# Head norm by pairs of heads with a power on GpSimd, own tokens in quarters, first loads on SyncE

### What is the reference?

```python
def reference(x, ...):
    h = rms_norm(x, norm1_w)
    g_q, g_k, g_v, g_r, g_low, s_q, s_k, s_v = split(h @ w_in)
    o_gla = gla_mixer(g_q, g_k, g_v, g_r, g_low, ...)   # 4 heads, dk 64, dv 128, gated linear attention
    o_swa = swa_sink_mixer(s_q, s_k, s_v, ...)          # 8 heads, window of 128, sinks, partial rotary
    x = x + concatenate([o_gla, o_swa]) @ w_out
    x = x + conv_ffn(rms_norm(x, norm2_w), ...)         # 1024 -> 2 x 2816, width 3, SiLU, -> 1024
    return rms_norm(x, final_norm_w)

# in gla_mixer, on each head's output o (128 wide):
    o = rms_norm(o, norm_w)
    return o * silu(r)
```

### Which lines change?

Own tokens come in four parts instead of two, each with its load, its h_hi, its square and its h_lo, and TensorE takes the first projection (`sk`) ahead of the mean square (`rstd`). SyncE issues the first loads of constants, columns and rows that GpSimd issued. The steps behind the state become items of `ORDER`, by pairs of heads, and stand among the window parts of the output projection (win2, win3) and the first state parts (part0, part1). The root is a power of -0.5 on GpSimd, on 64 partitions for each pair, without Ln, Exp and the Newton step. The other lists of `ORDER` are rearranged as well; that of SyncE and the ends of the others are shown.

```diff
+OWN_PARTS = 4
 ORDER = {
     "sp": """
-        own0 w_0 own1 w_1 w_2 wkl0 wkl1 w_3 w_4 wkl2 wkl3 w_5 wlow w_6 window masks w_7
+        own0 w_0 own1 own2 own3 w_1 consts wkl0 w_2 w_3 cols0a wkl1 cols0b w_4 rows0 wkl2 w2 cols1 wkl3 rows1
+        w_5 window masks wlow w_6 w_7
     "loads": """
-        params w2 consts pos cols0b cols0a cols1 rows1 rows0
+        params pos
     "pe": """
-        rstd sk sv sq0 Ka_0 sq1 rope_sq0 Kb_0 Ka_1 rcol rope_sq1 lowT_0 Kb_1 pre_0 sq2 lowT_1 rope_sk sq3 pre_1
+        sk rstd sv sq0 Ka_0 rcol sq1 rope_sq0 Kb_0 Ka_1 lowT_0 Kb_1 pre_0 sq2 lowT_1 sq3 pre_1 cum_0 low KXa_0
...
-        span8 KXc_13 KXa_13 KXb_13 KXd_13 vC pv2 S0 S1 intra1 intra0 win1 win0
+        KXc_13 KXb_13 span8 KXa_13 KXd_13 pv2 vC S0 S1 intra0 gla0 intra1 gla1 osum0 osum1 win0 win1 win2
+        spread0 spread1 win3 part0 part1
     "act": """
-        h0 w_0 square0 w2 square1 h1 w_1 sine w_2 cols_0 wkl0 rstd sk cols_1 wkl1 w_3 rows_0 wkl2 sq0 wkl3 w_4
+        h0 square0 w_0 h1 square1 h2 h3 square2 w_1 sk square3 w_2 wkl0 w_3 rstd wkl1 cols_0 sine wkl2 sq0 w2
...
-        pre_13 ghi_13 cum_13 sums w_18 w_19 pv2 mix S0 vC silu S1
+        turn21 cum_12 lowT_13 pre_13 ghi_13 cum_13 w_18 silu w_19 sums vC pv2 mix S0 w_20 w_21 osq0 S1 w_22 osq1
+        w_23 mixhi0 mixhi1
     "dve": """
-        h_lo0 tables w_0 rope h_lo1 w_1 rstd w_2 wkl0 cols_0 newton sv wkl1 w_3 cols_1 wkl2 sine wkl3 rope_sq0
+        h_lo0 w_0 h_lo1 h_lo2 h_lo3 w_1 rope rstd w_2 wkl0 wkl1 newton cols_0 sv w_3 wkl2 tables wkl3 cols_1 w_4
...
-        cum_12 span6 pre_13 glo_13 span7 cum_13 span8 sums mix w_18 w_19
+        rows_13 cum_12 span5 pre_13 glo_13 span6 cum_13 span7 span8 w_18 sums mix w_19 w_20 ogate0 w_21 ogate1
+        oms0 w_22 oms1 omix0 omixlo0 omix1 omixlo1 w_23

     def spread_bank(h):
-        return (r_ps, a_ps)[h % 2][:, 0:MIX]
+        return own[:, h, 0:MIX] if h < 2 else (r_ps, a_ps)[h % 2][:, 0:MIX]

 # GpSimd
+            for pair in range(2):
+                r = rows_of(pair)
+                pool.wait_ge(sem("o_ms"), pair + 1)
+                pool.tensor_tensor(rst[r, 0:MIX], msq[r, 0:MIX], nhalf[r, :].to_broadcast([DK, MIX]), ALU.pow
+                                   ).then_inc(sem("o_rstd"), 1)

 # TensorE
+                elif item in ("win2", "win3"):
+                    pe.wait_ge(sem("o_gated"), int(item[3]) + 1)
+                    project_out(int(item[3]), from_window)
+                elif item in ("part0", "part1"):
+                    project_out(int(item[4]), range(2))
+                elif item in ("gla0", "gla1"):
+                    pair = int(item[3])
+                    pe.wait_ge(sem("state"), 2 * pair + 2)
+                    pe.wait_ge(sem("q_from_state"), 1)
+                    for par in range(2):
+                        pe.matmul(head_bank(2 * pair + par), state[rows_of(par), pair, :], qb[rows_of(par), pair, :],
+                                  start=False, stop=True).then_inc(sem("gla_o"), 1)
+                elif item in ("osum0", "osum1"):
+                    pair = int(item[4])
+                    for h in (2 * pair, 2 * pair + 1):
+                        pe.wait_ge(sem("o_sq"), h + 1)
+                        last = pe.matmul(a_ps[32 * h:32 * h + 32, 0:MIX], ones[:, 0:32], onum[:, h, :], start=True, stop=True)
+                    last.then_inc(sem("o_sum"), 1)
+                elif item in ("spread0", "spread1"):
+                    pair = int(item[6])
+                    pe.wait_ge(sem("o_rstd"), pair + 1)
+                    pe.wait_ge(sem("o_gated"), 2 * pair + 2)
+                    pe.wait_ge(sem("state"), 4)
+                    for h in (2 * pair, 2 * pair + 1):
+                        pe.matmul(spread_bank(h), heads[64 * pair:64 * pair + 64, h, :], rst[64 * pair:64 * pair + 64, 0:MIX],
+                                  start=True, stop=True).then_inc(sem("o_spread"), 1)
...
+            pe.wait_ge(sem("mix_in"), GH)
+            for m in range(4, EARLY):
                 project_out(m, from_window)
             for m in range(KD):
...
+                ks = range(2, GH) if m < 2 else from_state if m < EARLY else [*from_window, *from_state]
+                project_out(m, ks).then_inc(sem("out_mm"), 1)

 # ScalarE
-            act.wait_ge(sem("o_ms"), 1)
-            did(act.activation(rst[:, 0:MIX], msq[:, 0:MIX], ACT.Ln))
-            act.activation(rst[:, 0:MIX], rst[:, 0:MIX], ACT.Exp, scale=-0.5).then_inc(sem("o_rst"), 1)

 # VectorE
-            dve.wait_ge(sem("o_rst"), 1)
-            sharpen(rst[:, 0:MIX], newton[:, 0:MIX], msq[:, 0:MIX])
-            dve.sem_inc(sem("o_rstd"), 1)
+                elif item.startswith("oms"):
+                    dve.wait_ge(sem("o_sum"), pair + 1)
+                    dve.tensor_scalar(msq[r, 0:MIX], a_ps[r, 0:MIX], 1.0 / DV, EPS, ALU.mult, ALU.add).then_inc(sem("o_ms"), 1)
```

More of the change, by code:

```diff
@@ L101 @@
 WINDOW_PARTS = ["0"] + [f"{t}{g}" for t in range(1, len(QTILES)) for g in range(KVH)]
+OWN_PARTS = 4
 FIRST = SH * HALO
-STATE = ["silu", "intra0", "sums", "S0", "S1", "intra1", "mix", "win0", "win1"]
+STATE = ["silu", "intra0", "sums", "S0", "S1", "intra1", "mix"] + [
+    n + p for n in ("gla", "osum", "spread", "part", "osq", "mixhi", "ogate", "oms", "omix", "omixlo") for p in "01"
+] + ["win0", "win1", "win2", "win3"]
 NO_PRODUCTS = STATE + [w + n for w in ("exp", "norm") for n in "012"] + """
-    square0 square1 newton h0 h1 h_lo0 h_lo1 rope sine gate_w lowb q_first diff levels0 levels1 levels2 levels3 mult times0 times1 times2 times3
+    square0 square1 square2 square3 newton h0 h1 h2 h3 h_lo0 h_lo1 h_lo2 h_lo3 rope sine gate_w lowb q_first diff levels0 levels1 levels2 levels3 mult times0 times1 times2 times3
     """.split()
@@ new lines @@
+        KXb_0 KXc_0 KXd_0 cum_1 rope_sk rope_sq1 Ka_2 k0 Kb_2 KXb_1 score1_0 KXc_1 KXa_1 rope_sq2 rope_sq3
+        lowT_2 KXd_1 pre_2 k1 Ka_3 Kb_3 cum_2 q1 KXb_2 KXc_2 lowT_3 KXa_2 pre_3 KXd_2 Ka_4 Kb_4 cum_3 q0 KXb_3
+        KXa_3 KXc_3 lowT_4 KXd_3 pre_4 score0 svT2 Ka_5 score1_1 Kb_5 r1 lowT_5 svT0 cum_4 pre_5 r0 KXb_4 gk
+        KXc_4 cum_5 KXa_4 KXd_4 Ka_6 KXa_5 Kb_6 KXc_5 KXb_5 turn0 KXd_5 r2 lowT_6 v0 Ka_7 pre_6 Kb_7 r3 lowT_7
+        cum_6 v1 pre_7 KXa_6 KXc_6 KXb_6 KXd_6 v2 cum_7 v3 Ka_8 Kb_8 KXc_7 KXb_7 lowT_8 KXa_7 pre_8 KXd_7 svT1
@@ new lines @@
+        Ka_9 turn11 cum_8 Kb_9 span0 KXb_8 lowT_9 KXc_8 pre_9 KXa_8 KXd_8 turn10 Ka_10 vA cum_9 Kb_10 pv1 KXa_9
+        lowT_10 score2_0 pre_10 KXc_9 KXb_9 KXd_9 pv0 vB cum_10 score2_1 Ka_11 Kb_11 span1 lowT_11 KXa_10 pre_11
+        KXc_10 KXb_10 KXd_10 span2 Ka_12 cum_11 Kb_12 span3 KXc_11 KXa_11 KXb_11 KXd_11 lowT_12 pre_12 turn20
+        Ka_13 span4 Kb_13 turn21 cum_12 lowT_13 span5 pre_13 KXb_12 KXc_12 span6 KXa_12 cum_13 KXd_12 span7
+        KXc_13 KXb_13 span8 KXa_13 KXd_13 pv2 vC S0 S1 intra0 gla0 intra1 gla1 osum0 osum1 win0 win1 win2
@@ L148 @@
[L148 to L152, removed]
@@ L153 @@
-        pre_13 ghi_13 cum_13 sums w_18 w_19 pv2 mix S0 vC silu S1
+        h0 square0 w_0 h1 square1 h2 h3 square2 w_1 sk square3 w_2 wkl0 w_3 rstd wkl1 cols_0 sine wkl2 sq0 w2
+        w_4 cols_1 wkl3 rcol rows_0 w_5 Kb_0 lowT_0 sq1 rows_1 Kb_1 w_6 pre_0 gate_w lowT_1 ghi_0 sq2 cols_2
+        cum_0 w_7 pre_1 w_8 ghi_1 sq3 cum_1 w_9 rows_2 cols_3 Kb_2 lowT_2 pre_2 w_10 ghi_2 rows_3 cum_2 cols_4
+        Kb_3 lowT_3 lowb pre_3 ghi_3 cum_3 rows_4 cols_5 Kb_4 w_11 lowT_4 svT2 pre_4 exp0 ghi_4 rows_5 Kb_5 w_12
@@ new lines @@
+        lowT_5 w_13 cum_4 pre_5 svT0 cols_6 ghi_5 gk cum_5 exp1 w_14 rows_6 Kb_6 turn0 w_15 cols_7 lowT_6 rows_7
+        pre_6 Kb_7 v0 ghi_6 diff w_16 cum_6 lowT_7 cols_8 w_17 v1 pre_7 ghi_7 cum_7 v2 cols_9 rows_8 Kb_8 lowT_8
+        pre_8 v3 svT1 ghi_8 levels0 turn11 cum_8 rows_9 Kb_9 cols_10 lowT_9 levels1 pre_9 ghi_9 turn10 vA cum_9
+        rows_10 Kb_10 pv1 lowT_10 cols_11 pre_10 ghi_10 levels2 pv0 vB cum_10 rows_11 Kb_11 cols_12 lowT_11
+        pre_11 ghi_11 exp2 cum_11 rows_12 Kb_12 cols_13 levels3 lowT_12 pre_12 turn20 ghi_12 rows_13 Kb_13
@@ L159 @@
[L159 to L163, removed]
@@ L164 @@
-        glo_11 rows_11 span3 cum_11 span4 Kb_12 norm2 cols_13 times3 pre_12 rows_12 span5 glo_12 rows_13 Kb_13
-        cum_12 span6 pre_13 glo_13 span7 cum_13 span8 sums mix w_18 w_19
+        h_lo0 w_0 h_lo1 h_lo2 h_lo3 w_1 rope rstd w_2 wkl0 wkl1 newton cols_0 sv w_3 wkl2 tables wkl3 cols_1 w_4
+        Kb_0 sine w_5 rope_sq0 Kb_1 w_6 pre_0 gate_w glo_0 rows_0 cum_0 pre_1 cols_2 glo_1 low rows_1 w_7
+        rope_sk cum_1 k0 rope_sq1 rows_2 Kb_2 score1_0 cols_3 rope_sq2 w_8 pre_2 rope_sq3 glo_2 k1 w_9 cum_2
@@ new lines @@
+        Kb_3 cols_4 rows_3 lowb pre_3 q1 glo_3 cum_3 w_10 q0 Kb_4 q_first cols_5 rows_4 score0 w_11 pre_4
+        score1_1 Kb_5 glo_4 r1 rows_5 cum_4 pre_5 r0 glo_5 norm0 cols_6 cum_5 w_12 gk w_13 w_14 Kb_6 cols_7 w_15
+        rows_6 r2 norm1 pre_6 Kb_7 glo_6 cum_6 w_16 r3 cols_8 w_17 pre_7 glo_7 cum_7 rows_7 mult Kb_8 levels0
```

(150 more changed lines are left out.)

5 lines of the change are left out of this document (removed).

### What did one profiled run look like?

The page is one execution under the profiler, slowest core; times in us unless marked ns, Lnnn a source line. Parts: engine busy times, 40 slices in busy tenths (PEclk is TensorE's granted clock), DMA queues, the critical chain, the costliest instruction groups (busy, mean ns, idle before and its releaser), DMA issues.

```text
span 450.1 us, 8195 instructions; the slowest of 8 cores (446.9 to 450.1 us)
## 1 busy us (share of the span) xinstructions
PE 421.9 (94%) x3146; PEld 390.6 (87%) x3146; DVE 342.4 (76%) x632; ACT 278.2 (62%) x501; POOL 52.1 (12%) x91
## 2 busy tenths in 40 slices
PE   0689999999999999999979999999999999999994
PEld 0389999989999979988959999999999999999993
DVE  0798886877877988886397689787877778778783
ACT  1986746487874786875565667555555556556543
POOL 4004022131221222220003100000000000000001
PEclk9999999999999999999999999999999999999998
DMA  7978435253512222221595746565656655655102
GB/s 204 248 257 239 128 105 186 82 201 129 177 71 93 95 95 95 95 95 49 152 316 126 241 150 186 185 189 182 178 181 186 182 177 190 185 185 186 48 0 93
DMA packets 19430, 69.34 MB, mean 154 GB/s; under 512 B 2211, under 2 KB 2355, under 8 KB 19392
## 3 DMA queue, kind: packets, MB, share of 16 engines
q1 hardware_dynamic: 14832, 52.74, 37.7%
q0 software_dynamic: 4416, 15.82, 11.1%
q10 hardware_dynamic: 144, 0.26, 0.2%
HBM read 67.77 MB, written 1.05 MB: 153 GB/s over the span
## 4 chain that ended last, share of the span: by engine, by line
PE 81%; DVE 8%; DMA 4%; ACT 3%; issue 2%; POOL 0%; DVEq 0%; ACTq 0%; POOLq 0%
PE kx_ps L578 9%; PE kx_ps L580 8%; PE kx_ps L579 8%; PE own_ps L578 8%; PE own_ps L580 8%; PE own_ps L579 8%; PE r_ps L578 4%; PE r_ps L580 4%; PE r_ps L579 4%; PE a_ps L578 4%; PE a_ps L580 4%; PE a_ps L579 4%; DMA x_rows_raw<-in_x_rows 2%; DMA params<-in_params 2%; PE own_ps L728 1%
## 5 line engine op out<-in xcount | busy, mean ns | idle before, releaser
L1266 DVE TENSOR_TENSOR w_split<-w_raw,w_split 128x1024 fp32r<-128x1024 f32 x92 | 111.9, 1218 | 2.7 <-ACT w_split L962 2.3
L962 ACT ACTIVATE w_split<-w_raw 128x1024 fp32r<-128x1024 f32 x92 | 95.7, 1048 | 0.7 <-DMA w_raw<-in_stream 0.6
L578 PE MATMUL own_ps<-h_hi,w_split 128*128 128x258 f32 (+1 forms) x320 | 91.9, 287 | 1.4 <-DVE h_lo L1382 1.4
L580 PE MATMUL own_ps<-h_hi,w_split 128*128 128x258 f32 (+1 forms) x320 | 91.2, 285 | 0.0
L579 PE MATMUL own_ps<-h_lo,w_split 128*128 128x258 f32 (+1 forms) x320 | 91.2, 285 | 0.0
L578 PEld LDWEIGHTS own_ps<-h_hi,w_split 128*128 128x128 f32 x320 | 60.4, 189 | 2.5 <-DVE h_lo L1382 1.7
L579 PEld LDWEIGHTS own_ps<-h_lo,w_split 128*128 128x128 f32 x320 | 60.4, 189 | 0.6
L580 PEld LDWEIGHTS own_ps<-h_hi,w_split 128*128 128x128 f32 x320 | 60.2, 188 | 0.0
L1211 ACT ACTIVATE conv_gate<-gate_scaled,params 128x256 f32<-128x256 f32 x22 | 13.2, 602 | 36.0 <-DVE gate_scaled L1661 36.0
L579 PE MATMUL kx_ps<-w_split,gated_hi 128*128 128x512 f32 x88 | 34.8, 395 | 0.0
L580 PE MATMUL kx_ps<-w_split,gated_lo 128*128 128x512 f32 x88 | 34.8, 395 | 0.0
(11 more groups left out here) (393 smaller groups left out, 1123.9 us busy)
## 6 DMA issues: line engine op xcount, KB each, us to landing
w_raw<-in_stream SPq DMA_DIRECT2D x92, 512.0 KB, 3.7
x_rows_raw<-in_x_rows POOLq DMA_DIRECT2D x14, 512.0 KB, 4.5
x_cols_raw<-in_x_cols POOLq DMA_DIRECT2D x13, 512.0 KB, 5.0
x_own<-in_x_own SPq DMA_DIRECT2D x2, 768.0 KB, 10.3
wkl_raw<-in_wkl SPq DMA_DIRECT2D x4, 272.0 KB, 13.3
x_cols_raw<-in_x_cols POOLq DMA_DIRECT2D x2, 256.0 KB, 16.4
masks_in<-in_masks SPq DMA_DIRECT2D x1, 512.0 KB, 7.5
final_norm<-in_final_norm_w POOLq DMA_DIRECT2D x1, 512.0 KB, 5.4
```

Source lines behind the costliest of these rows:

```text
L578: pe.matmul(dst, lhs[0], rhs[0], start=first, stop=False, skip_group_check=check)
L580: return pe.matmul(dst, lhs[1], rhs[0], start=False, stop=last, skip_group_check=check)
L962: act.activation(w_parts[slot(n)][0], w_raws[slot(n)][:], ACT.Copy).then_inc(sem("w_hi"), 1)
L1266: dve.tensor_tensor(lo, w_raws[slot(n)][:], hi.bitcast(F32), ALU.subtract).then_inc(sem("w_lo"), 1)
```

### How fast was the old version?

| what | value |
|---|---|
| median of 3 runs | 452.03 us (451.24 to 482.39) |
| profiled execution | 451.92 us, span 450.1 us on its slowest core |
| spans of the 8 cores | 446.9 to 450.1 us |
| PE (TensorE matmul) busy | 421.9 us, 94% |
| DVE (VectorE) busy | 342.4 us, 76% |
| ACT (ScalarE) busy | 278.2 us, 62% |
| POOL (GpSimd) busy | 52.1 us, 12% |
| 20 to 30 us of the span: PE, DVE, ACT busy | 8.59, 9.54, 7.51 of 10 us |
| 225 to 240 us: PE, DVE, ACT busy | 12.46, 11.22, 7.78 of 15 us |
| the chain that ended last | PE 81%, DVE 8%, DMA 4%, ACT 3%, issue 2% |
| DMA of params on that chain | 1.28 to 10.99 us |

### What happened to the run time?

New time over old: 1.180, so slower.

The changed kernel takes 534.68 us (median of 4 runs, 532.48 to 535.22) against 452.54 us for the kernel before: 1.180 times as long, 95% interval 1.177 to 1.183, or 82.1 us more. In some executions of any of these kernels the cores of one die have a lower granted clock and the time is some per cent longer (the 482.39 us before is one), and the ratios leave these out.

A forecast was written before the change was run, and what follows sets the result against it. The prediction took TensorE to bound the kernel, busy 422 of 450 us with work nearly unchanged; 452.0 less 2 at the start and 1 behind the state gave 449.0 us, 80% range 445.8 to 456.

The forecast's parts named there:

- the price of a power: Steps behind the state: each of two GpSimd powers on 258 columns estimated at 2 to 3 us, the pair 4 to 6.
- The rival that was written down: Powers behind the state: 6 us per 64x258, pair 12 against 4.3 of cover, time near 457 us; slower by over 2%: 0.12.
- gains of 2 and 2.5: 2 us counted at the start of the kernel, and the 2.5 us TensorE idled behind the state before.
- The cover: Behind the state: three window projections, 4.3 us, stand between the sums and the spread while GpSimd makes the powers.
- The 1 us forecast for this stage: Steps behind the state: TensorE waits about 1 to 2.5 us for the powers against 2.5 idle before, winning about 1.
- The start: First projections and mean square: sk first, by quarters; sv through at 29.6 us against 32.3, 2.7 us won, 2 counted.

### Why was the prediction wrong?

The forecast was 449.0 us, range 445.8 to 456, and 83% on a change within 2%; measured were 534.7 us.

**The main cause: the root of the head norm as a power on GpSimd.** The two powers over 64 partitions and 258 columns took 42.4 and 41.5 us, one behind the other, and TensorE waited 38.4 and 39.5 us for them, 77.9 in all. With the root alone put back on ScalarE and VectorE, and everything else as changed, the kernel took 452.3 us against 452.5 before (ratio 0.9998, interval 0.9978 to 1.0018). The powers thus cost 82.4 us, all of the slowdown. The 4.5 us beyond the waits are slower matmuls: TensorE was busy 429.4 us with the powers and 424.9 without on the slowest cores, and 426.6 and 421.5 by the median of the eight. Its granted clock was 0.50 (1.2 GHz) in most of the first long wait, in the second, and until about 7 us after it, with matmuls starting 0.21 us apart instead of 0.12. The Trainium skill, "TensorE: Matmul & The Clock Gate", section "What's actually happening", gives 1.2 GHz for the idle array; the trace agrees with its 0.50.

**The step that failed: the price of a power, taken as 2 to 3 us for 258 columns.** It was guessed from two rows of the profile before, 0.85 us as the mean of a power on one column and 1.06 us for an add over 258, as if a wide power were an add with a dearer start. Neither row says what one more column of a power costs. The trace of before did hold an upper price (first and second line: adding epsilon to one column, and the power on it; shortest, median and longest in ns):

```profile
L556 POOL TENSOR_SCALAR x_eps<-x_ms x14: 220/222/1096, 35.1 to 195.2; 128x1 f32<-128x1 f32 x14
L558 POOL TENSOR_TENSOR x_rstd<-x_eps,minus_half x14: 567/582/1539, 36.3 to 195.5; 128x1 f32<-128x1 f32 x14
```

The power took 0.36 us more than the cheaper instruction by the medians. If every column pays that, 258 columns take up to 93 us, as an estimate from these two lines. The measured 0.163 us a column is a little under half of it. The rival that was written down (each column pays for the root anew) had the right form, but at 6 us for 258 columns, a number that no row gave. The range therefore stopped at 456 where the rows allowed more than 500.

**Smaller slips of the same forecast, which didn't decide it.** Two powers of 2 to 3 us less 4.3 us of cover leave at most 1.7 us of waiting, not 1 to 2.5. The rival's sum, 12 us less 4.3 of cover against gains of 2 and 2.5, comes to 455 and not 457 us. And what left ScalarE and VectorE was Ln, Exp and one Newton step of three instructions, not three steps.

**What goes into the price.** With one power over 128 partitions and 258 columns in place of the root of the kernel before, and nothing else changed, the power took 42.4 us and the kernel 496.9 us. With the two powers of the changed kernel cut to 129 of the 258 columns, each took 21.4 us and the kernel 495.2 us. So the price goes by columns, the same for 64 and 128 partitions, and the split by pairs of heads bought the same columns twice. How much of it the power itself takes, and how much the exponent, which is read as one column spread over 258, was not separated. What it replaced was small: before, mean square to finished root took 2.4 us (228.70 to 231.10 us) on two engines.

**The cover was sized rightly and did not matter.** Three window projections, 4.3 us, stood ahead of the first spread; against one power of 42 us they hide a tenth. With the root back on ScalarE and VectorE the waits of 1.6, 0.4 and 0.5 us shrank to 0.2 and 0.2, and the stretch from the state to the down-projection went from 55.9 to 53.2 us on the slowest cores. The 1 us forecast for this stage, net of the powers, was 2.7 us without them.

**The start won more than forecast, and the kernel kept none of it.** The forecast was 2.7 us, of which 2 were counted, from first projections and a mean square that end at 29.6 us instead of 32.3. The 32.3 was read from a listing that stopped short; in the kernel before they end at 33.3 us. In the changed kernel they end at 27.7, which is 5.6 us sooner on the slowest cores and 3.7 by the median of the eight. TensorE began at 12.4 us where 15 were forecast, since params had landed by 8.2 us instead of 11.0 (8.3 against 9.5 by the median). But with the root put back the time is that of before, and by the median the state is reached at 209.5 against 209.7 us: the gain is used up between there and the state, where the tiles of earlier tokens run. The down-projection begins 3.0 us sooner by the median (262.6 against 265.6 us). The kernel before with the steps behind the state by pairs alone, own tokens still in halves, has that too (262.5), so it comes from these steps. On the slowest core only 0.4 us are left of it (266.2 against 266.6), as that core reaches the state 2.3 us later than the slowest before, and the metric is the slowest. That core lost TensorE time among the tiles: busy 7.5 of 10 us at 120 us, at a granted clock of 0.85. ScalarE's waits for the rows of the next tile rose there from 7.1 to 16.7 us, and by the median from 9.0 to 12.7; without the quarters and the new order they were 8.0. This is read from one profiled execution of each kernel, on two chips. That the waits for loads brought on the drop of the clock was not tested, nor which of the quarters, the moved loads and the order of the tiles lengthened them.

### What carries over to other kernels?

Before a function goes to an engine where it has only run on one column, price the column: take the narrow instruction less the cheapest other one of that width as an upper price of each column, and use it as the rival's time until a wide one has been timed. Where an instruction is charged by columns, a split by partitions multiplies the price, so split only what is hidden. A gain at the start counts only if it is still there at the end: follow several landmarks through all cores, the slowest above all, before adding it to the sum. And see that a listing reaches past the event that is read from it.

### What did the runs show of the hardware?

- A power on GpSimd (tensor by tensor, f32) costs 0.16 us a column: 42.0 us for 64x258, 42.4 for 128x258, 21.4 for 64x129, each with its exponent read as one column spread over all. It is 40 times an add of the same shape on the same engine (1.06 us), and about 17 times the 2.4 us in which ScalarE and VectorE made the root before.
- The Trainium skill, "GPSIMD Engine Reference", section 4.1 "Engine selection", has two-input elementwise work (add, multiply, maximum) about 2 times slower on GpSimd than on VectorE. An add of 128x258 agrees roughly (1.06 us against 0.42 for VectorE's tensor by tensor instructions of that shape). A power is far from an add: 42.4 us of GpSimd at that shape. No run here has one on VectorE.
- The two powers of the changed kernel took 42.4 and 41.5 us. VectorE was busy for only 1.5 us of the first and 1.6 of the second, so how a power fares beside a busy VectorE isn't shown.
